# The opening of a gated linear attention: context normalised during the previous phase, its first projections put beside the latents' norm

## The edit

The context is loaded at the start of `down1b` and is normalised, modulated and split within its units 2 to 14; the high and low parts (`uc`, `ucz`) lie in room that `mg` has given back. `gla_context_pe` is new: it projects the context for the gate's rank ahead of the norm's closing sums, and for the first head's keys and first pair of value tiles behind them, into banks 7 and 3. The norm's sums leave out the two products with `epsilons`, since each squared gain gets an epsilon added ahead (`double_gains`), and the GLA norm's sum is closed first; the root of the other norm moves behind the modulation. The gate's latents are closed before the latents' keys, whose projection is cut in two around the first gate product. The first half of the next head's keys moves into `gla_period_pe`.

```diff
 def q_use(h):
-    return 0 if h == 0 else 6 * h + 2
+    return 6 * h
 
 
 def k_use(h):
-    return 1 if h == 0 else 6 * h
+    return 1 if h == 0 else 6 * h - 2
 
 
 def v_use(h, pair):
-    return 6 * h + 3 + pair
+    return 6 * h + 1 + pair
 
 
 def r_use(j):
-    return 24 + j
+    return 22 + j
...
-        gu = Region(RM, 16384)
-        uch = gu.take("uch", [P, KT, TC], f32r)
-        ucl = gu.take("ucl", [P, KT, TC], f32r)
+        uc = Region(RM, 14336).take("uc", [P, KT - 1, 2, TC], f32r)
+        ucz = nc.alloc_sbuf_tensor_at("ucz", [P, 2, TC], f32r, offset=base + (PAR_BYTES + 31) // 32 * 32 + 4 * CCOL["resets"])
...
-            act.activation(nsq[:, 1, :], f.x(j), ACT.Square, scale=f.gain(j)).then_inc(norm_sem["sq"], 1)
+            act.activation(nsq[:, 1, :], f.x(j), ACT.Square, scale=gains[:, j:j + 1]).then_inc(norm_sem["sq"], 1)
+        def double_gains(act):
+            act.activation(gains[:], par[:, PCOL["final_norm"]:PCOL["final_norm"] + KT], ACT.Square)
+            act.drain()
+            act.activation(gains[:], gains[:], ACT.Ln, bias=eps)
+            act.drain()
+            act.activation(gains[:], gains[:], ACT.Exp, scale=0.5)
+            act.drain()
 
 
 
         def double_act(act, f, g):
-            act.wait_ge(norm_sem["summed"], f.one + 2)
+            act.wait_ge(norm_sem["summed"], f.one + 1)
             act.activation(g.rs[:], g.bank[:], ACT.Ln, scale=1.0 / D, bias=eps_squared)
             act.drain()
             act.activation(g.rs[:], g.rs[:], ACT.Exp, scale=-0.5).then_inc(norm_sem["rs"], 1)
+            act.wait_ge(norm_sem["summed"], f.one + 2)
             g.modulate(act)
+        def double_root(act, f):
             act.activation(f.rs[:], f.bank[:], ACT.Ln, scale=1.0 / D, bias=eps)
             act.drain()
             act.activation(f.rs[:], f.rs[:], ACT.Exp, scale=-0.5).then_inc(norm_sem["rs"], 1)
@@ -543,14 +558,12 @@
             pool.drain()
 
         def double_pe(pe, f, g):
-            def sums(i, half, start):
-                pe.matmul(f.bank[:], ones, half(0), start=start, stop=not start)
-                pe.matmul(g.bank[:], ones, half(1), start=start, stop=False)
-                return pe.matmul(g.bank[:], epsilons, half(0), start=False, stop=not start)
             pe.wait_ge(norm_sem["added"], f.adds + 2 * (KT - 1))
-            sums(0, lambda i: nt[:, i, :], True)
+            pe.matmul(g.bank[:], ones, nt[:, 1, :], start=True, stop=False)
+            pe.matmul(f.bank[:], ones, nt[:, 0, :], start=True, stop=False)
             pe.wait_ge(norm_sem["sq"], f.all + 2 * KT)
-            sums(1, lambda i: nsq[:, i, :], False).then_inc(norm_sem["summed"], 2)
+            pe.matmul(g.bank[:], ones, nsq[:, 1, :], start=False, stop=True).then_inc(norm_sem["summed"], 1)
+            pe.matmul(f.bank[:], ones, nsq[:, 0, :], start=False, stop=True).then_inc(norm_sem["summed"], 1)
...
         def keys_ctx_pe(pe, h):
-            n, use = k_at(h), k_use(h) + 1
-            pe.wait_ge(G["uc_l"], 1)
-            bank_ready(pe, use)
-            part(pe, gla_bank(use)[:, :TC], whi[:, n % SLOTS, :], wlo[:, n % SLOTS, :], range(KT), ctx_h, ctx_l
-                 ).then_inc(unit_done, 1)
+            n = k_at(h)
+            if h == 0:
+                pe.wait_ge(w_split, GLA0 + n + 1)
+                out, done = psum[7][:, TC:], G["c0_p"]
+            else:
+                bank_ready(pe, k_use(h) + 1)
+                out, done = gla_bank(k_use(h) + 1)[:, :TC], unit_done
+            part(pe, out, whi[:, n % SLOTS, :], wlo[:, n % SLOTS, :], range(KT), ctx_h, ctx_l).then_inc(done, 1)
...
+        def values_bank(h, pair):
+            return psum[3] if h == 0 and pair == 0 else gla_bank(v_use(h, pair))
...
         def down1b_pe(pe):
             for u in range(16):
-                if u == 14:
+                if u == 11:
                     pe.wait_ge(G["c_add"], KT - 1)
...
         def down1b_act(act, square):
             for u in range(16):
                 split_hi(act, "down1b", u // 4, u % 4)
-                if u == 4:
-                    act.wait_ge(N2["ada_used"], ADA_PIECES[2])
-                if 6 <= u < 14:
-                    j = u - 6
+                if u == 0:
+                    act.preload_act_table_set("natural_log_exp_and_others")
+                    double_gains(act)
+                if 2 <= u < 10:
+                    j = u - 2
                     act.wait_ge(G["xc_ld"], 16)
                     wait(act, G["c_add"], j - 1)
                     act.activation(csq[:, j % 2, :], xc[:, j, :], ACT.Square).then_inc(G["c_sq"], 1)
+                if u == 4:
+                    act.wait_ge(N2["ada_used"], ADA_PIECES[2])
                 if u >= 4 and u % 2 == 0:
                     square(u // 2 - 2, 0)
-                if u == 11:
+                if u == 7:
                     act.wait_ge(G["wa1_ld"], 16)
+                    act.wait_ge(N2["ada_fold"], 24)
                     act.activation(wa1h[:], wa1[:], ACT.Copy).then_inc(G["wa1_h"], 1)
-                if u == 14:
-                    act.preload_act_table_set("natural_log_exp_and_others")
+                if u == 12:
                     act.wait_ge(G["c_sum"], 1)
                     act.activation(crs[:], psum[4][:, :TC], ACT.Ln, scale=1.0 / D, bias=eps)
                     act.drain()
                     act.activation(crs[:], crs[:], ACT.Exp, scale=-0.5).then_inc(G["c_rs"], 1)
-            for j in (6, 7):
-                square(j, 0)
+                if u == 14:
+                    act.wait_ge(G["c_u"], 1)
+                    act.activation(uc[:, :, 0, :], xc[:, 0:KT - 1, :], ACT.Copy)
+                    act.activation(ucz[:, 0, :], xc[:, KT - 1, :], ACT.Copy).then_inc(G["uc_h"], 1)
+            square(6, 0)
+            hi_part(act, GLA0 + 3, 0)
+            square(7, 0)
...
-                if u == 12:
+                if u == 8:
                     dve.wait_ge(G["wa1_h"], 1)
                     dve.tensor_tensor(wa1l[:], wa1[:], wa1h[:].bitcast(f32), ALU.subtract).then_inc(G["wa1_l"], 1)
-                if u == 15:
+                if u == 12:
                     dve.wait_ge(G["c_rs"], 1)
+                    dve.tensor_tensor(xc[:], xc[:], crs[:].unsqueeze(1).to_broadcast([P, KT, TC]), ALU.mult)
+                    dve.drain()
+                if u == 13:
                     for j in range(KT):
-                        dve.scalar_tensor_tensor(xc[:, j, :], xc[:, j, :], g1s[:, 16 + j:17 + j], crs[:], ALU.mult, ALU.mult)
-                    dve.drain()
-                    for j in range(KT):
-                        dve.tensor_scalar(xc[:, j, :], xc[:, j, :], mod[:, 96 + j:97 + j], None, ALU.add
-                                          ).then_inc(G["c_u"], 1)
+                        dve.tensor_scalar(xc[:, j, :], xc[:, j, :], g1s[:, 16 + j:17 + j], mod[:, 96 + j:97 + j],
+                                          ALU.mult, ALU.add)
+                if u == 14:
+                    dve.drain().then_inc(G["c_u"], 1)
+                    dve.wait_ge(G["uc_h"], 1)
+                    dve.tensor_tensor(uc[:, :, 1, :], xc[:, 0:KT - 1, :], uc[:, :, 0, :].bitcast(f32), ALU.subtract)
+                    dve.tensor_tensor(ucz[:, 1, :], xc[:, KT - 1, :], ucz[:, 0, :].bitcast(f32), ALU.subtract)
+                    dve.drain().then_inc(G["uc_l"], 1)
...
+            lo_part(dve, GLA0 + 3, 0)
+        def gla_context_pe(pe):
+            pe.wait_ge(G["wa1_l"], 1)
+            pe.wait_ge(G["uc_l"], 1)
+            pe.wait_ge(N2["ada_mod"], 3)
+            part(pe, psum[7][:, :TC], wa1h[:], wa1l[:], range(KT), ctx_h, ctx_l).then_inc(G["c0_p"], 1)
+            double_pe(pe, norm_f1, norm_g)
+            keys_ctx_pe(pe, 0)
+            values_pe(pe, 0, 0)
+            values_pe(pe, 0, 1)
 
         def gla_start_pe(pe):
-            pe.wait_ge(w_split, GLA0 + 1)
+            gla_context_pe(pe)
             bank_ready(pe, q_use(0))
-            pe.wait_ge(G["wa1_l"], 1)
-            pe.wait_ge(G["c_rs"], 1)
             for k in range(KT):
                 norm_g.ready(pe, k + 1)
-                part(pe, psum[4][:], wa1h[:], wa1l[:], [k], u_h, u_l)
+                mm = part(pe, psum[4][:], wa1h[:], wa1l[:], [k], u_h, u_l)
+                if k == KT - 1:
+                    mm.then_inc(G["az_d"], 1)
                 mm = part(pe, gla_bank(q_use(0))[:], whi[:, 0, :], wlo[:, 0, :], [k], u_h, u_l)
             mm.then_inc(unit_done, 1)
-            keys_lat_pe(pe, 0, 0, KT)
-            pe.wait_ge(G["uc_l"], 1)
-            part(pe, psum[5][:, :TC], wa1h[:], wa1l[:], range(KT), ctx_h, ctx_l).then_inc(G["az_d"], 1)
-            keys_ctx_pe(pe, 0)
+            keys_lat_pe(pe, 0, 0, 4)
             pe.wait_ge(G["az_a"], 1)
             gate_pe(pe, 0, 0)
-            values_pe(pe, 0, 0)
-            values_pe(pe, 0, 1)
+            keys_lat_pe(pe, 0, 4, KT)
             gate_pe(pe, 0, 1)
             values_pe(pe, 0, 2)
             values_pe(pe, 0, 3)
```

(127 more changed lines are left out.)

## What the kernel has to compute

```python
x = x + gate2 * (hid @ w_down)                       # the way down of the first block's MLP
h_lat = rms_norm(x, final_norm)                      # end of the first block
a_lat = rmsnorm(h_lat, norm1_g) * (1 + scale_l) + shift_l
a_ctx = rmsnorm(ctx, norm1_g) * (1 + scale_c) + shift_c     # the context, 256 tokens
def project(a):                                      # for a_ctx and for a_lat
    q, k, v, r = split(a @ w_in, [512, 1024, 2048])  # 4 heads; q, k 128 and v 256 wide per head
    for d in range(2):                               # two directions
        z = (a @ w_a1[d]) @ w_a2[d] + b_a[d]         # gate of rank 16
        log_a = log_sigmoid(z) / 16
o_lat = scan(latents, starting from the state that the scan over the context leaves)
h_lat = h_lat + gate * ((head_rmsnorm(o_lat) * silu(r)) @ w_o)
```

## Where the time went without the edit

| | |
|---|---|
| median of three runs | 1884.67 us (1883.17 to 1885.0) |
| profiled execution | 1885.47 us, span 1883.8 us |
| TensorE matmul (PE) busy | 1792.2 us, 95% of the span |
| TensorE weight load (PEld) busy | 1466.6 us, 78% |
| VectorE (DVE) / ScalarE (ACT) / GpSimd (POOL) busy | 1049.8 / 794.3 / 229.9 us |
| mean granted TensorE clock | 0.978 of full speed |

### Profiler output for the unedited kernel

The page is one execution under the profiler, slowest core; times in us unless marked ns, Lnnn a source line. Parts: engine busy times, 40 slices in busy tenths (PEclk is TensorE's granted clock), DMA queues, the critical chain, the costliest instruction groups (busy, mean ns, idle before and its releaser), DMA issues.

```text
span 1883.8 us, 25771 instructions
## 1 busy us (share of the span) xinstructions
PE 1792.2 (95%) x8510; PEld 1466.6 (78%) x8510; DVE 1049.8 (56%) x1492; ACT 794.3 (42%) x1131; POOL 229.9 (12%) x309
## 2 busy tenths in 40 slices
PE   6889999999999999989999999889999989999997
PEld 4667777777888888868888888678888868888885
DVE  4677777775237766558755655465556443323333
ACT  4466666664222222255314534554432365214522
POOL 0111111110001220122121225021110100000001
PEclk8899999999999999999999999889999999999999
DMA  9233333333335553326555552011112212322231
GB/s 314 63 120 104 104 109 100 101 101 126 131 115 186 193 200 120 101 96 208 176 192 176 190 200 91 23 35 46 45 41 73 90 67 100 101 100 89 96 104 56
DMA packets 70565, 220.57 MB, mean 117 GB/s; under 512 B 9024, under 2 KB 17472, under 8 KB 70496
## 3 DMA queue, kind: packets, MB, share of 16 engines
q1 hardware_dynamic: 51664, 160.73, 25.1%
q0 software_dynamic: 17696, 56.70, 9.4%
q10 hardware_dynamic: 1136, 2.23, 0.4%
HBM read 217.39 MB, written 2.23 MB: 117 GB/s over the span
## 4 chain that ended last, share of the span: by engine, by line
PE 74%; DVE 10%; ACT 6%; DVEq 5%; issue 3%; ACTq 2%; DMA 1%; SPq 0%
PE bank L381 19%; PE bank L380 19%; PE bank L382 19%; PE bank L1018 2%; PE bank L1019 2%; PE bank L1020 2%; DVE xs L702 1%; DVEq L723 1%; DVE bc L702 1%; PE bank L1063 1%; PE bank L1064 1%; PE bank L1065 1%; PE bank L411 1%; DVE es L725 1%; PE bank L412 1%
## 5 line engine op out<-in xcount | busy, mean ns | idle before, releaser
L366 DVE TENSOR_TENSOR wlo<-wraw,whi 128x1024 fp32r<-128x1024 f32 x280 | 347.9, 1243 | 270.7 <-ACT whi L355 252.2
L355 ACT ACTIVATE whi<-wraw 128x1024 fp32r<-128x1024 f32 x280 | 295.9, 1058 | 469.0 <-PE bank L382 388.9
L380 PE MATMUL bank<-uhi,whi 128*128 128x512 f32 x1212 | 478.3, 395 | 2.1 <-DVE wlo L366 2.1
L382 PE MATMUL bank<-uhi,wlo 128*128 128x512 f32 x1212 | 472.8, 390 | 0.0
L381 PE MATMUL bank<-ulo,whi 128*128 128x512 f32 x1212 | 472.7, 390 | 0.0
L380 PE MATMUL bank<-vhi,whi 128*128 128x512 f32 x688 | 268.1, 390 | 0.0
L382 PE MATMUL bank<-vhi,wlo 128*128 128x512 f32 x688 | 267.7, 389 | 0.0
L381 PE MATMUL bank<-vlo,whi 128*128 128x512 f32 x688 | 267.6, 389 | 0.0
L380 PEld LDWEIGHTS bank<-uhi,whi 128*128 128x128 f32 x1212 | 228.4, 188 | 49.1 <-DVE wlo L366 2.6
L382 PEld LDWEIGHTS bank<-uhi,wlo 128*128 128x128 f32 x1212 | 228.1, 188 | 48.0
L381 PEld LDWEIGHTS bank<-ulo,whi 128*128 128x128 f32 x1212 | 228.2, 188 | 46.3 <-issue 0.2
(11 more groups left out here) (328 smaller groups left out, 2231.4 us busy)
## 6 DMA issues: line engine op xcount, KB each, us to landing
wraw<-in_units SPq DMA_DIRECT2D x280, 512.0 KB, 3.5
aring<-in_ada POOLq DMA_DIRECT2D x160, 256.0 KB, 3.6
slab<-in_ada SPq DMA_DIRECT2D x32, 256.0 KB, 6.9
es<-decay_rows POOLq DMA_DIRECT2D x32, 256.0 KB, 3.8
eac<-decay_rows POOLq DMA_DIRECT2D x32, 128.0 KB, 2.9
x<-in_xT SPq DMA_DIRECT2D x2, 1024.0 KB, 8.4
xr<-in_xT ACTq DMA_DIRECT2D x1, 2048.0 KB, 11.5
outT<-xr SPq DMA_DIRECT2D x8, 256.0 KB, 2.1
```

The costliest lines, as they stand in the source:

```text
L355: act.activation(whi[:, at % SLOTS, :], wraw[:, at % RAW, :], ACT.Copy).then_inc(w_hi, 1)
L366: dve.tensor_tensor(wlo[:, at % SLOTS, :], wraw[:, at % RAW, :], whi[:, at % SLOTS, :].bitcast(f32), ALU.subtract).then_inc(w_split, 1)
L380: pe.matmul(out, wh, rhs_hi(k), start=first and k == 0, stop=False)
L382: mm = pe.matmul(out, wl, rhs_hi(k), start=False, stop=last and k == KT - 1)
```

## Timing with the edit

Faster: a run takes 0.96% less time than it did.

The changed kernel took 1866.39 us as the median of four runs (1865.32 to 1868.33), the kernel before 1884.84 us (1883.17 to 1885.74): 18.45 us less, ratio 0.9904, 95% interval 0.9887 to 0.9921. The forecast was 1872.5 us with a range of 1867 to 1878, so the gain is half as large again as the 12 us forecast. The two profiled executions took 1865.32 and 1885.47 us, 20.15 us apart.

What follows compares the result with a forecast made beforehand. TensorE was taken to bound the kernel, except where it waits for the norm and the gate's logarithms. Roughly 15 us to be had, less 2 and 1 us given back, left 12 us: 1872.5 us, range 1867 to 1878.

Steps and rivals of the forecast that it cites:

- The main cause: Around the norm: 96 matmuls, 13 us, moved into TensorE's idle gaps of 4.73 and 4.63 us, with half-speed work around them.
- The opening: From the norm's gaps through the first tiles: roughly 15 us to be had on TensorE.
- The sum: On TensorE: 9.4 us idle, some 3 us slow sums, 2 us lost clock, about 1 us epsilon products; roughly 15 us.
- half-speed sums: Norm's closing sums on TensorE: run at half speed beside the gaps, some 3 us to gain.
- lost clock over the first tiles: TensorE after the norm's gaps: granted clock 0.86, so 0.14 lost over 16 us, 2 us to gain.
- two products with an epsilon: Norm's sums on TensorE: leaving out the epsilon products gains about 1 us.
- The wait before the turned keys: After the first gate product: some 6 us less TensorE work, so a wait of 5 to 6 us, 2 us longer.
- The step that failed outright: First period: the half key projection moved there fills less of the wait for the scores, costing another 1 us.
- The strongest way to a slower kernel: Last way down: added VectorE and ScalarE work delays weight splits, gate's chain takes the gain; about 1889 us, slower 0.03.

## Afterwards

### Why the forecast of a gain was right and its size too small

**The main cause was named rightly, and it has two parts.** The gain comes first of all from TensorE's waits around the latents' norm: 4.73 us for the last squares and 4.63 us for the first normalised tile, with TensorE at half speed behind each. Both waits are gone and the granted clock is 1.00 there, which with two products fewer makes 17.1 of the 22.2 us that the trace gains. One part is the order, the context's projections put into the waits. With them put behind the latents' again and all else as changed, the kernel took 1877.23 us against 1866.39: 10.8 us, of which 2.5 us are a wait that this order itself brings, so about 8. The other part is a norm that ends sooner: VectorE adds the last tile 2.80 us earlier, since the context's work no longer stands before it, and the closing sums have two products fewer. With the old order back but this kept, the waits were 1.9 and 3.8 us, and the clock lost only 1.7 us there. Its opening took 39.07 us up to the first gate product against 28.63, so without its own wait 8.0 us more. That leaves some 9 of the 17.1 us to this part, an estimate, as it was not run by itself.

**The opening was mis-sized, 15 us for 17.1.** The sum had 9.4 us of waits, 3 us of half-speed sums, 2 us of lost clock over the first tiles and 1 us for two products with an epsilon. The trace gives 14.1 us less up to the first gate product, although 48 matmuls of the first value pair (5.8 us at 0.12) came into that stretch and 12 of the keys (2.8 us at 0.23) left it: 14.1 + 5.8 - 2.8 = 17.1 us. The waits were 9.4 us, as in the sum. The half-speed sums cost 2.9 us (5.5 us for three products at 0.86 us each at full speed), as forecast. The two products left out are 1.7 us and not 1. And the lost clock over the first tiles is 3.0 us and not 2, since the window of 0.86 began at 1194 us and the tiles at 1192.37: 15 matmuls stand 0.43 us apart and 0.227 us from there on, which is 15 x 0.20 = 3 us.

```profile
1197.62 0.63 PE L1018 MATMUL bank<-uhi,wa1h 128*128 128x512 f32 x1
1198.05 0.63 PE L1019 MATMUL bank<-ulo,wa1h 128*128 128x512 f32 x1
1198.48 0.43 PE L1020 MATMUL bank<-uhi,wa1l 128*128 128x512 f32 x1
1198.75 0.39 PE L1018 MATMUL bank<-uhi,whi 128*128 128x512 f32 x1
1198.98 0.40 PE L1019 MATMUL bank<-ulo,whi 128*128 128x512 f32 x1
```

That the clock is on the path was shown by itself: with 34 products that nobody reads in each of the two gaps, the old kernel took 1880.07 us against 1885.20, 5.1 us less, with the granted clock at 1.00 instead of 0.55 to 0.86 and an opening 4.8 us shorter. Its profiled execution gained another 3.2 us at the scores, where nothing had been changed, so the 5.1 us are not all shown to lie in the opening. The Trainium skill, "TensorE: Matmul & The Clock Gate", section "Wait — 56ns, not 53.3ns?", gives 426.7 ns from start to start for 512 columns at 1.2 GHz and 215.7 ns at 2.4 GHz. The trace agrees with 0.43 us at the lower level and has some 5% more, 0.227 us, at the upper.

**The wait before the turned keys grew by 0.7 us, not 2.** The forecast was that TensorE, with less work left between the first gate product and the turned keys, would wait 5 to 6 us there. The wait went from 3.60 to 4.30 us. The forecast took all 6 us of the value pair as missing in that stretch. But the change also cut the latents' keys in two and put a half behind the first gate product, so only 3.0 us left it, and the chain over ScalarE and VectorE shortened by 2.3 us.

**The step that failed outright had the wrong sign.** It said that moving half of the next head's keys into the first period fills less of the wait for the scores and costs 1 us. The opposite happened. The half was moved to where TensorE waits: in the kernel before it stood ahead of the first scores, and behind them came a 2.20 us wait, with nothing left to do in it. Behind that wait the granted clock fell to half, and the work from the second to the third scores took 11.08 us. In the changed kernel that wait is gone and the same work took 6.22 us. The forecast had no term for this stretch at half speed. From the first turned keys to the first sums over a head's output the change gained 5.8 us in the trace. Moving this half alone, in the otherwise old kernel, gave 1881.14 us against 1885.20 (ratio 0.9979, interval 0.9970 to 0.9989), 4.1 us less, with the 11.08 us down to 6.22. Putting it back into the changed kernel brought the wait of 2.20 us and a stretch of 11.05 us back in the profile; in time this was 1869.82 us against 1866.39, with overlapping intervals. So the term is a gain of about 4 us in time, and 5.8 us in the profiled execution, where a loss of 1 us was forecast.

**The terms together.** Forecast: 15 - 2 - 1 = 12 us. Trace: 17.1 - 0.7 + 5.8 = 22.2 us, less 0.6 us by which the stretch began later and 1.5 us that were lost again behind it: 20.1 us, the distance of the two profiled spans (1883.8 and 1863.7). The medians are 18.45 us apart.

**The strongest way to a slower kernel did not come.** It was that the added work of VectorE and ScalarE delays the splitting of the weights in the last way down, at about 1889 us. TensorE ran without a wait from 1000 to 1176 us in both kernels.

**What stays open.** The shorter sums and the earlier last add, some 9 us of the opening by the estimate above, were not run apart from each other or from the new order. The 0.6 us were not followed up; the 1.5 us lie behind a wait of 5.95 us in the next phase that stands in both kernels, where the granted clock of one window was 0.94 instead of 0.96. Both are within what the runs of one kernel differ by (1882.11 to 1888.14 us for the old one in 20 runs). Why the same wait of 2.20 us is followed by 10 us at half speed in one kernel and by 3.5 us in another is not settled, and it may change from one execution of a kernel to the next: with the half put back, two executions had a mean granted clock of 0.983 (1867.28 and 1868.48 us) and two 0.979 and 0.980 (1873.61 and 1871.16 us).

### What to carry to other kernels

When work is moved, ask for every piece which wait it leaves and which it enters: here half a weight unit, 2.8 us of work, was worth 4 us by its place alone. Price a wait of TensorE as the wait plus what runs at half speed behind it, read from the spacing of the matmuls there (0.43 against 0.23 us). Work that depends on nothing in a norm belongs beside the norm, and where there is none, even products that nobody reads bought 5 us. And before crediting a filled wait to the filling, look at whether the awaited result also comes sooner: here 3.7 of 9.4 us of waiting had gone by that alone.

### What was not expected of the hardware

A wait of only 2.20 us, with a 3.60 us wait and a spell at half clock some 10 us ahead of it, was followed by a fall of the granted clock. The fall lasted until the third scores in two kernels (11.08 and 11.05 us between the scores), and about 3.5 us in a third, with the same wait (7.87 us between them). So the price of one and the same wait varied from about 1.6 to 4.9 us beyond itself. In the changed kernel a wait of 0.49 us before the fourth scores, at 1246.5 us, was followed by a granted clock of 1.00 (window from 1250 to 1270 us).
